# Spreading the small sample-state products over the large ones in a one-step hybrid decoder

**Profile.** One profiled execution on the slowest core, in us unless ns is written; L12 is line 12 of the kernel. 1 busy time (PEld: TensorE's weight loads), 2 busy tenths in 40 slices (PEclk: granted clock), 3 DMA queues, 4 the chain that ended last, 5 costly groups with the idle time before them and its releaser, 6 DMA issues.

```text
span 856.0 us, 16296 instructions
## 1 busy us (share of the span) xinstructions
PE 839.6 (98%) x6678; PEld 828.6 (97%) x6678; DVE 504.7 (59%) x598; ACT 355.1 (41%) x432; POOL 151.2 (18%) x198
## 2 busy tenths in 40 slices
PE   7999999999999999999999999999999999999996
PEld 6999999999999999999999999999999999999996
DVE  4464568676997444254556554455445455778873
ACT  4553234232444223222333534444433434644574
POOL 3010041422334203100000222222121222000020
PEclk9999989999999999999999999999999999999998
DMA  8662534352329999932133212221333313655522
GB/s 259 203 191 85 170 101 131 116 190 99 102 81 151 208 277 208 230 119 93 55 98 99 99 58 90 98 87 60 98 98 98 98 43 97 240 172 170 170 68 105
DMA packets 116504, 111.55 MB, mean 130 GB/s; under 512 B 4597, under 2 KB 110793, under 8 KB 116444
## 3 DMA queue, kind: packets, MB, share of 16 engines
q1 hardware_dynamic: 95404, 87.71, 32.6%
q0 software_dynamic: 20896, 22.68, 13.8%
q10 hardware_dynamic: 160, 0.53, 0.2%
HBM read 104.94 MB, written 29.04 MB: 157 GB/s over the span
## 4 chain that ended last, share of the span: by engine, by line
PE 94%; DVE 3%; ACT 1%; issue 1%; DMA 1%; DVEq 0%; SPq 0%; ACTq 0%
PE mm L1580 71%; PE mm L1895 8%; PE ax L1599 7%; PE ax L1895 6%; PE ax L1604 2%; DVE grs L1122 1%; DMA x_nat<-in_x_prompt 1%; DVE wlo L1112 1%; ACT whi L790 0%; PE mm L1592 0%; ACT nhi L790 0%; DVE ysil L1351 0%; ACT yhi L790 0%; ACT L790 0%; ACT resid L790 0%
## 5 line engine op out<-in xcount | busy, mean ns | idle before, releaser
L1580 PE MATMUL mm<-nhi,whi 128*128 128x272 f32 x1408 | 297.2, 292 | 2.1 <-DVE gsig L1118 1.2
L1580 PE MATMUL mm<-nhi,wlo 128*128 128x272 f32 x1408 | 293.3, 290 | 0.0
L1580 PE MATMUL mm<-nlo,whi 128*128 128x272 f32 x1408 | 292.8, 290 | 0.0
L1580 PEld LDWEIGHTS mm<-nhi,whi 128*128 128x128 f32 x1408 | 224.0, 190 | 5.2 <-issue 2.6
L1580 PEld LDWEIGHTS mm<-nlo,whi 128*128 128x128 f32 x1408 | 223.6, 190 | 0.0
L1580 PEld LDWEIGHTS mm<-nhi,wlo 128*128 128x128 f32 x1408 | 222.2, 191 | 0.0
L790 ACT ACTIVATE whi<-raw 128x2048 fp32r<-128x2048 f32 (+2 forms) x58 | 104.1, 1795 | 104.8 <-PE mm L1580 103.0
L1112 DVE TENSOR_TENSOR wlo<-raw,whi 128x2048 fp32r<-128x2048 f32 x53 | 122.6, 2313 | 38.1 <-ACT whi L790 38.0
L790 ACT ACT_TABLE_LOAD x23 | 29.5, 1283 | 58.4 <-DVE ext L1419 56.8
L790 ACT ACTIVATE whi<-ring 128x1408 fp32r<-128x1408 f32 x25 | 34.6, 1383 | 44.1 <-PE ax L1895 24.0
L1895 PE MATMUL mm<-bhi,whi 128*128 128x272 f32 x176 | 51.4, 292 | 0.0
(11 more groups left out here) (281 smaller groups left out, 1230.7 us busy)
## 6 DMA issues: line engine op xcount, KB each, us to landing
raw<-in_w_up SPq DMA_DIRECT2D x44, 512.0 KB, 4.0
raw<-in_w_in SPq DMA_DIRECT2D x42, 512.0 KB, 4.9
ring<-w_sums SPq DMA_DIRECT2D x16, 704.0 KB, 4.1
w_sums<-in_w_down SPq DMA_DIRECT2D x12, 704.0 KB, 6.8
w_sums<-in_w_down POOLq DMA_DIRECT2D x12, 704.0 KB, 18.1
ring<-in_w_down SPq DMA_DIRECT2D x9, 704.0 KB, 4.6
w_sums<-w_sums POOLq DMA_DIRECT2D x8, 704.0 KB, 8.8
raw<-in_w_o SPq DMA_DIRECT2D x8, 512.0 KB, 3.9
```

The lines of the kernel that those rows point to most:

```text
L1580: ins = pe.matmul(mm[:, 2 * j + a, 0:HALF], w, x[:, kx, HALF * a:HALF * (a + 1)], start=first and n == 0 and m == 0, stop=last and n == le ...
```

**Old kernel.**

- median of 3 runs: 855.36 us
- profiled execution, its own time: 857.79 us
- its span: 856.0 us
- TensorE busy: 839.6 us (98%)
- VectorE busy: 504.7 us (59%)
- ScalarE busy: 355.1 us (41%)
- GpSimd busy: 151.2 us (18%)
- mean granted TensorE clock: 0.988
- TensorE's share of the chain that ended last: 94%

**Reference program.**

```python
D_MODEL, SEQ, DEC_BATCH, DEC_SEQ, CHUNK, D_FF = 1024, 512, 8, 4, 64, 2816
def chunked_gated_linear(q, k, v, log_a, s0):        # per chunk of a sequence
    b = jnp.cumsum(ai, axis=2)
    q_dec, k_dec = qi * jnp.exp(b), ki * jnp.exp(-b)
    scores = jnp.where(mask, jnp.einsum('bhid,bhjd->bhij', q_dec, k_dec), 0.0)
    o = (jnp.einsum('bhij,bhjv->bhiv', scores, vi)
         + jnp.einsum('bhid,bhdv->bhiv', q_dec, S))   # the state's share of the output
    S_new = exp(b_last) * S + jnp.einsum('bhjd,bhjv->bhdv', k_tail, vi)

def layer(x, pos, s_ret, s_gla, conv_prev, ...):
    proj = rmsnorm(x, ln1) @ w_in                     # 1024 x 5648
    rq, rk, rv, rg, gq, gk, gv, gg, ga, m_r, m_g = split_cols(proj)
    o_r, s_ret_new = chunked_gated_linear(rotary(rq), rotary(rk), rv, log_g, s_ret)   # 4 heads, 128 x 128
    y_r = (group_rmsnorm(o_r, g_ret) * jax.nn.silu(rg)) @ w_ret_out
    o_g, s_gla_new = chunked_gated_linear(gq, gk, gv, log_a, s_gla)                   # 4 heads, 64 x 128
    y_g = (group_rmsnorm(o_g, g_gla) * jax.nn.silu(gg)) @ w_gla_out
    h = x + (jax.nn.sigmoid(m_r) * y_r + jax.nn.sigmoid(m_g) * y_g) @ w_o
    ...                                               # ConvFFN
```

**Modification.** The group of eight sequences in `gx` and in `ro` is cut into the first four and the last four. The last four become steps of their own, `gy` and `rx`, which stay on the buffer of their `gx` or `ro` and close it, so that ScalarE copies it out there. The lists place `gy` with the state update `gw` between the halves of the next large product, and `rx` with `rw` half a large product behind `ro`; `rk`, `rs`, `rp`, the norms and the last turned values `v` move along. Two large products more, (7, 0) and (9, 1), are cut in halves. No product is added or left out.

```diff
--- before.py
+++ after.py
@@ -148,30 +148,31 @@
         (1, 0): [("vec",)], (1, 1): [("cache",)], (2, 1): [("sc",)], (3, 0): [("z",), ("zs",), ("la",)], (3, 1): [("v", 0)],
         (4, 0): [("v", 1)], (4, 1): [("b", 0), ("v", 2), ("ex", 0)],
         (5, 0): [("v", 3)], (5, 1): [("kt", 0), ("gs", 0), ("rope", 0)],
-        (6, 0): [("gu", 0), ("gt", 0), ("rope", 1)], (6, 1): [("go", 0), ("gx", 0), ("gw", 0), ("rope", 2)],
+        (6, 0): [("gu", 0), ("gt", 0), ("rope", 1)], (6, 1): [("go", 0), ("gx", 0), ("rope", 2)],
         (7, 0): [("gw", 1), ("b", 1), ("rope", 3)], (7, 1): [("ex", 1), ("rope", 4)],
         (8, 0): [("kt", 1), ("gs", 1), ("rope", 5)], (8, 1): [("gu", 1), ("gt", 1), ("rope", 6)],
-        (9, 0): [("go", 1), ("gx", 1), ("gw", 2), ("rope", 7)], (9, 1): [("gw", 3), ("v", 4), ("gsq", 0)],
+        (9, 0): [("go", 1), ("gx", 1), ("rope", 7)], (9, 1): [("gw", 3), ("v", 4), ("gsq", 0)],
         (10, 0): [("v", 5), ("gn", 0), ("gsq", 1)],
         (10, 1): [("v", 6), ("gn", 1), ("gsq", 2)],
-        (11, 0): [("v", 7)],
-        (11, 1): [("gn", 2), ("gsq", 3)],
-        (12, 0): [("gn", 3), ("rsq", 0)],
-        (12, 1): [("ro", 1), ("rw", 1), ("sl", 0), ("sl", 1), ("sl", 2), ("y1", 0), ("y1", 1)],
-        (13, 0): [("rs", 2), ("rp", 2), ("y1", 2)],
-        (13, 1): [("ro", 2), ("rw", 2), ("rsq", 2), ("sl", 3), ("sl", 4), ("sl", 5), ("y1", 3), ("y2", 1), ("y2", 2)],
-        (14, 0): [("rs", 3), ("rp", 3), ("ri", 2), ("y2", 3), ("y1", 4)],
-        (14, 1): [("rn", 3), ("sl", 6), ("sl", 7), ("ri", 3), ("y2", 5), ("y1", 6), ("y2", 6), ("y1", 7), ("y2", 7)],
+        (11, 0): [("rx", 0), ("rw", 0)],
+        (11, 1): [("gn", 2), ("rk", 1), ("gsq", 3), ("gi", 2)],
+        (12, 0): [("rp", 1), ("ro", 1), ("gi", 3)],
+        (12, 1): [("rk", 2), ("rs", 2), ("sl", 0), ("sl", 1), ("sl", 2), ("y1", 0), ("y1", 1)],
+        (13, 0): [("ro", 2), ("y1", 2)],
+        (13, 1): [("rn", 1), ("rk", 3), ("rsq", 2), ("ri", 1), ("sl", 3), ("sl", 4), ("sl", 5), ("y1", 3), ("y2", 1)],
+        (14, 0): [("rn", 2), ("ro", 3), ("ri", 2), ("y2", 2), ("y2", 3), ("y1", 4)],
+        (14, 1): [("rn", 3), ("sl", 6), ("sl", 7), ("ri", 3), ("y2", 5), ("y1", 6), ("y1", 7), ("y2", 6), ("y2", 7)],
     }
 
     within = {
-        (10, 1): [("rk", 0), ("gi", 0)], (11, 0): [("rs", 0), ("rp", 0), ("gi", 1)],
-        (11, 1): [("ro", 0), ("rw", 0)], (12, 0): [("rk", 1), ("gi", 2)],
-        (12, 1): [("rs", 1), ("rp", 1), ("gi", 3)],
-        (13, 0): [("rn", 0), ("rk", 2), ("rsq", 1), ("ri", 0)],
-        (13, 1): [("rn", 1), ("ri", 1), ("y2", 0)],
-        (14, 0): [("rn", 2), ("rk", 3)],
-        (14, 1): [("ro", 3), ("rw", 3), ("rsq", 3), ("y1", 5), ("y2", 4)],
+        (7, 0): [("gy", 0), ("gw", 0)], (9, 1): [("gy", 1), ("gw", 2)],
+        (10, 1): [("rk", 0), ("rs", 0), ("gi", 0)], (11, 0): [("rp", 0), ("ro", 0), ("gi", 1)],
+        (11, 1): [("v", 7)], (12, 0): [("gn", 3), ("rs", 1), ("rsq", 0)],
+        (12, 1): [("rx", 1), ("rw", 1)],
+        (13, 0): [("rn", 0), ("rp", 2), ("rsq", 1), ("ri", 0)],
+        (13, 1): [("rx", 2), ("rw", 2), ("y2", 0)],
+        (14, 0): [("rs", 3), ("rp", 3)],
+        (14, 1): [("rx", 3), ("rw", 3), ("rsq", 3), ("y1", 5), ("y2", 4)],
     }
     order = [("n1",), ("split", 1)]
     for u in range(U_GATE):
@@ -894,7 +895,8 @@
                 aux_wait_filled(act, s)
                 st.did(act.activation(gla_out(2 * p)[:, 0:SEQ], bank(s, 0), ACT.Copy))
                 run(gla_out(2 * p + 1)[:, 0:SEQ], bank(s, 1), ACT.Copy, drained_sem(s))
-            elif k == "gx":
+            elif k == "gy":
+                s = ("gx", s[1])
                 aux_wait_filled(act, s)
                 act.wait_ge(qbs_ready, 2 * s[1] + 2)
                 st.did(act.activation(gla_out(2 * s[1])[:, SEQ:NT], bank(s, 0)[:, 0:NS], ACT.Copy))
@@ -923,7 +925,8 @@
                 half = RET_DK // 2
                 st.did(act.activation(swp[0:half, :], qk[half:P, i, :], ACT.Copy))
                 run(swp[half:P, :], qk[0:half, i, :], ACT.Copy, swapped)
-            elif k == "ro":
+            elif k == "rx":
+                s = ("ro", s[1])
                 aux_wait_filled(act, s)
                 st.did(act.activation(qk[:, s[1], 0:SEQ], bank(s, 0), ACT.Copy))
                 run(qk[:, s[1], SEQ:NT], bank(s, 1)[:, 0:NS], ACT.Copy, drained_sem(s))
@@ -1659,6 +1662,12 @@
                 first_unit(c - 1)
         first_unit(NJ - 1)
 
+        def sample_states(h, sequences):
+
+            for b in sequences:
+                t = slice(DEC_SEQ * b, DEC_SEQ * (b + 1))
+                small(bank(("ro", h), 1)[:, t], s0r[h % 2][:, b, :], rqs[:, t], start=False, stop=b == DEC_BATCH - 1)
+
         half_done = False
         for s in ORDER:
             k = s[0]
@@ -1761,18 +1770,21 @@
                     for i, r in enumerate(PAIR):
                         small(bank(s, i)[:, t], gst[r, p, c - 1, :], gqk[r, p, t], start=False, stop=True,
                               done=filled_sem(s) if i and c == NC - 1 else None)
-            elif k == "gx":
+            elif k in ("gx", "gy"):
+
                 p = s[1]
-                aux_wait_drained(pe, ("gt", p))
-                pe.wait_ge(s0g_in, 16 * (p + 1))
-                pe.wait_ge(qbs_ready, 2 * p + 2)
-                aux_take(pe, s)
-                for i in range(2):
-                    h = 2 * p + i
-                    small(bank(s, 0)[:, NS * i:NS * (i + 1)], vgs[:, DV * h:DV * (h + 1)], gss[i][:, :], start=i == 0,
-                          stop=False)
+                s = ("gx", p)
+                if k == "gx":
+                    aux_wait_drained(pe, ("gt", p))
+                    pe.wait_ge(s0g_in, 16 * (p + 1))
+                    pe.wait_ge(qbs_ready, 2 * p + 2)
+                    aux_take(pe, s)
+                    for i in range(2):
+                        h = 2 * p + i
+                        small(bank(s, 0)[:, NS * i:NS * (i + 1)], vgs[:, DV * h:DV * (h + 1)], gss[i][:, :], start=i == 0,
+                              stop=False)
                 out = bank(s, 0)[:, 0:2 * NS].rearrange("p (h t) -> p h t", h=2)
-                for b in range(DEC_BATCH):
+                for b in range(4) if k == "gx" else range(4, DEC_BATCH):
                     t = slice(DEC_SEQ * b, DEC_SEQ * (b + 1))
                     small(out[:, :, t], s0g[:, b, :], qbs[:, :, t], start=False, stop=b == DEC_BATCH - 1,
                           done=filled_sem(s) if b == DEC_BATCH - 1 else None)
@@ -1820,9 +1832,11 @@
                           stop=j == 0)
                 pe.wait_ge(s0r_in[h % 2], 16 * (h // 2 + 1))
                 small(bank(s, 1)[:, 0:NS], vrs[:, DV * h:DV * (h + 1)], rss[:, :], stop=False)
-                for b in range(DEC_BATCH):
-                    t = slice(DEC_SEQ * b, DEC_SEQ * (b + 1))
-                    small(bank(s, 1)[:, t], s0r[h % 2][:, b, :], rqs[:, t], start=False, stop=b == DEC_BATCH - 1)
+                sample_states(h, range(4))
+            elif k == "rx":
+                h = s[1]
+                s = ("ro", h)
+                sample_states(h, range(4, DEC_BATCH))
                 aux_wait_drained(pe, ("rp", h))
                 pe.wait_ge(rqd_ready, h + 1)
                 for j in range(1, NJ):
```

**After the run.** Slower: a run takes 0.56% more time than it did.

The kernel after takes 861.32 us (median of 8 runs, 860.18 to 862.75), the kernel before, on the same chip, 856.19 us. The ratio is 1.0056, with a 95% interval of 1.004 to 1.0073: some 5 us slower. The profiled execution of after took 860.58 us, its span is 858.8 us and its mean granted clock 0.994, against 856.0 us and 0.988 in the profile before. So the clock did rise. TensorE's busy time fell from 839.6 to 836.2 us, and the time still grew.

A forecast was written before the change was run, and what follows sets the result against it. TensorE, busy for 98% of the span, was taken to set the time. From 855.4 us, 4 us of clock won and 1.1 us for cuts (0.3) and new waits (0.8) gave 852.5 us, range 849.7 to 855.2.

The forecast's parts named there:

- three stretches: Granted clock of TensorE at 0.57 over 8 us, 0.79 over 8 us and 0.89 over 16 us, 6.9 us lost in all.
- some 4 us of it: Clock time to be won, out of some 5 us that the median run was taken to lose.
- the first place: Where the clock was 0.57 over 8 us (3.4 us lost); small products up to mid-group stay, so its fall might stay.
- the groups of 4- and 8-column products: Sixteen small products applying sample states, in a row with other small products; each clock fall comes at or just behind them.
- the term for new waits: TensorE's new waits after the change, 0.8 us, added to 0.3 us for cuts to make 1.1 us.
- a single new place: Third head's keys turned and scores made together, right behind a weight split on VectorE; a similar place cost TensorE 0.7 us.
- The price of a cut in a large product: Two more cuts of a large product, some 0.15 us each, 0.3 us in all.
- The way to a slower end: VectorE, draining two steps behind a split, delays TensorE 2 us at three heads, half the falls stay: 859.4 us; slower: chance 0.07.

**Why the prediction was wrong.**

The prediction was 852.5 us, faster; the kernel takes 861.3 us, 5.1 us more than before (ratio 1.0056, 1.004 to 1.0073).

**The main cause: new waits of TensorE on the queues of VectorE and GpSimd.** In the part of the program that the change rearranges TensorE waited 2.1 us before and 8.7 us after: 3.6 us for the drained turned keys of three heads, 2.5 us for drained scores, 2.6 us for values that GpSimd spreads. When VectorE alone took the keys ahead of a weight split, with TensorE's program untouched, the kernel took 857.5 us; with the state updates of two heads moved half a large product later as well, it took 856.3 us, 0.9998 of before. So two edits that remove 5.3 us of waits (8.7 to 3.4) give back 5.0 us. The whole change costs 8.6 us in time x granted clock, an estimate of the time without falls of the clock (847.5 us before, 856.1 after); a better clock gives back some 3.4 us of that.

- **That TensorE sets the time, that it lost clock in three stretches, and that the change would win some 4 us of it: right for the whole change, in part by luck.** The mean granted clock rose from 0.990 (median of the executions of before) to 0.994, which is 0.004 x 857 = 3.4 us. But the gain is no sum of places. With only the GLA groups halved and moved the median clock was 0.990, with only the retention steps moved it was 0.989, and neither is better than before. That part of the fall at the first place would stay was so in the profile of after (0.57 over 8 us became 0.79), while four other kernels with the same products there had 1.00 in theirs. A large pair of products starts every 0.25 us at the higher level and every 0.45 us in a fall. The Trainium skill, in "TensorE: Matmul & The Clock Gate" (What's actually happening), says that a gate sets the clock by how busy TensorE has been lately. The profile's busy time doesn't show that here: TensorE was busy for 8.00 of 8.00 us where the clock was 0.57. The falls in the profile of before stood behind rows of small products and not behind idle time.
- **That the groups of 4- and 8-column products are behind the falls: borne out in the new order.** With all groups put back whole there and every other step left in its new place, the kernel took 869.0 us at a clock of 0.985, 7.7 us more than with halved groups, while time x clock was the same within the scatter (855.8 and 856.1 us). But whole groups had 0.990 in the old order and 0.985 in the new one, so part of the 7.7 us that halving saves in the new order only mends what that order does to the clock; why it does so stays open.
- **The step that failed: the term for new waits, put at 0.8 us.** Waits grew by 6.6 us, from 2.1 to 8.7. The prediction took one wait of the old order, 0.7 us for head 3's turned keys, as the price of a single new place, the keys and scores of the third head (head 2). The new order has five waits on VectorE, of 0.3 to 2.2 us, 6.1 us in all: four of them behind a weight split and the longest behind a reciprocal. Behind a large product VectorE first scales it (0.7 us), waits for ScalarE's half of the weight split (1.3 us) and splits (2.3 us or more), and only then takes the keys (1.7 us): at head 2 it was done 6.0 us behind the product, and TensorE was back at the same buffer after 4.8. The trace of before already has all four durations in a row:

```profile
199.00 0.72 DVE L1118 TENSOR_TENSOR ysil<-mm,rstd 128x544 f32<-128x544 f32 x1 [1.79 <-PE mm L1580]
201.01 2.29 DVE L1112 TENSOR_TENSOR wlo<-raw,whi 128x2048 fp32r<-128x2048 f32 x1 [1.28 <-ACT whi L790]
203.47 0.75 DVE L1308 TENSOR_SCALAR rkn<-ax,c 128x512 f32<-128x512 f32 x1 [0.16 <-PE ax L1604]
...
204.87 0.34 DVE L1313 TENSOR_SCALAR rks<-ax,c 32x128 f32<-32x128 f32 x1
```

- **A wait that the prediction did not have at all: GpSimd's.** Between the state updates of two heads GpSimd spreads the next head's values in a chain of four operations, which took 4.2 us in the profile of after and 5.7 us in that of before, where a whole large product covered it. With the update moved between the halves of a product, half a product (3 us) is left, and TensorE waited 1.31 us twice; with the next update moved by half a product these waits were gone, one of 1.1 us for a drained update had come, and the kernel took 858.7 us.
- **The price of a cut in a large product, put at 0.15 us: not seen.** Two further cuts, made along with the later updates, left time x clock where the waits alone would put it (1.6 us less with 1.4 us less of waits; with VectorE's new order 2.0 less with 2.0 less). Of the 8.6 us that the change costs in time x clock the waits are 6.6. The other 2.0 us are in TensorE's busy time (busy time x clock of the profiled executions is 829.5 us before and 831.2 after) and were not tied to one cause. In the retention stretch the large products' busy time fell by 1.77 us, but TensorE's total by 0.49 us only, so large and small products overlap less there.
- **The way to a slower end was named, and given a chance of 0.07.** It was that VectorE makes TensorE wait 2 us at each of three heads while half of the falls stay, 859.4 us. The first half of it is close to what happened: TensorE waited for VectorE at three heads, 1.3, 1.6 and 3.2 us. Its chance was too low.

**What to carry to other kernels.**

When small steps on a full engine are spread out or moved, lay the queues of the engines that drain them beside the new order. For each buffer, set the time from the filling step to the end of the drain, with all that stands ahead of it in that queue, against the large work that is left in between. Time x granted clock takes the clock out of a comparison; here it showed that the costs of the GLA part and of the retention part add up (3.4 and 5.0 us of 8.6) when the plain times did not (4.0 and 7.2 us, against 5.1 for both together). If a rearrangement loses, the cheaper cure may be on the other engine: taking the turned keys of three heads, and one head's scores, ahead of the weight split in VectorE's order gave back 3.8 us.

**What the runs showed of the hardware that was not expected.**

- The clock fell in stretches where TensorE was busy all the time: 0.57 over 8 us with 8.00 of them busy, before the change, behind sixteen products of 8 columns, which the profile counts as busy like any other.
- The falls differ from one execution of the same kernel to the next. With only the GLA groups halved and moved the mean clock lay between 0.986 and 0.995 and the time between 855.5 and 864.0 us; the kernel before stayed within 0.988 to 0.992. The profiled execution alone says little on what the median loses.
- The same products in the same order gave three different clocks. From 100 to 132 us TensorE's list is the same in the kernel after, in that with only the GLA part of the change, and in that with VectorE's new order. The kernel after had a fall at the first place (0.79 from 108 to 116 us) and none behind its wait of 1.31 us. The second had none at the first place and 0.89 from 116 to 132 us, behind a wait of 1.77 us. The third had no fall in either stretch, with a wait of 1.76 us. So neither the order nor the length of the wait alone decides where the clock falls.
